# Two of the 24 weight residuals of each expert group computed on GpSimd instead of VectorE

### What is the reference?

```python
def moe_ffn(h, w_router, b_router, w_gate_up, b_gate_up, w_down, b_down):
    ...
    xb = hf[row_tok].reshape(n_blocks, MOE_BLOCK, d)

    def expert_block(args):
        xe, e = args
        gu = xe @ w_gate_up[e] + b_gate_up[e]
        gate, up = jnp.split(gu, 2, axis=-1)
        gate = jnp.minimum(gate, SWIGLU_LIMIT)
        up = jnp.clip(up, -SWIGLU_LIMIT, SWIGLU_LIMIT)
        act = gate * jax.nn.sigmoid(SWIGLU_ALPHA * gate) * (up + 1)
        return act @ w_down[e] + b_down[e]

    yb = lax.map(expert_block, (xb, block_e))
    y_rows = yb.reshape(n_rows, d) * row_w[:, None].astype(yb.dtype)
    return jnp.zeros_like(hf).at[row_tok].add(y_rows).reshape(bsz, s_len, d)
...
        x = x + g1 * (mixed @ w_out[l])
        h2 = rms_norm(x, norm2_w[l]) * (1 + sc2) + sh2
        x = x + g2 * moe_ffn(h2, ...)
```

### Which lines change?

In every group the last two of the four residual pieces of slab 2 (k = 4 to 7) are computed by GpSimd, at the end of its body for the group, that is after it has gathered the next group's tokens and scattered the results of the group before. They count on a semaphore of their own, `wlp_ok`; TensorE waits on it for these two pieces, and the load that takes slab 2's buffer next waits on both semaphores. The operation and its operands are the same.

```diff
--- before.py
+++ after.py
@@ -1345,7 +1345,7 @@
         bhi_ok, bhl_ok, pick_ok = sem("d_bhi_ok"), sem("d_bhl_ok"), sem("d_pick_ok")
         entry_in = [sem(f"d_entry_in{b}") for b in range(2)]
         xg_in = [sem(f"d_xg_in{b}") for b in range(2)]
-        whi_ok, wlo_ok = sem("d_whi_ok"), sem("d_wlo_ok")
+        whi_ok, wlo_ok, wlp_ok = sem("d_whi_ok"), sem("d_wlo_ok"), sem("d_wlp_ok")
         xt_mm = [sem(f"d_xt_mm{b}") for b in range(2)]
         h32_ok = [sem(f"d_h32_ok{b}") for b in range(2)]
         xthi_ok = [sem(f"d_xthi_ok{b}") for b in range(2)]
@@ -1356,9 +1356,16 @@
         y_st = [sem(f"d_y_st{b}") for b in range(2)]
         CRED = 2 * DN
 
+        POOL_SLABS, HALF = (2,), NP // 2
+        own_pieces = [HALF if j in POOL_SLABS else NP for j in range(SLABS)]
+        PER_DVE, PER_POOL = sum(own_pieces), HALF * len(POOL_SLABS)
+
         def split_by_dve(g, j, pieces):
 
-            return NP * (SLABS * (g + 1) + j) + pieces
+            return PER_DVE * (g + 1) + sum(own_pieces[:j]) + pieces
+
+        def split_by_pool(g, j, pieces):
+            return PER_POOL * (g + 1) + HALF * POOL_SLABS.index(j) + pieces
 
         def groups(eng, body, wants_two=True):
 
@@ -1410,7 +1417,9 @@
 
                 def load(e, g, j):
                     gb, jb = (g, j - NRAW) if j >= NRAW else (g - 1, j - NRAW + SLABS)
-                    sp.wait_ge(wlo_ok, split_by_dve(gb, jb, NP))
+                    sp.wait_ge(wlo_ok, split_by_dve(gb, jb, own_pieces[jb]))
+                    if jb in POOL_SLABS:
+                        sp.wait_ge(wlp_ok, split_by_pool(gb, jb, HALF))
                     to = raw[j % NRAW]
                     if j < GU:
                         for h in range(2):
@@ -1434,7 +1443,8 @@
                     for j in range(1, SLABS):
                         load(e, g, j)
 
-                sp.sem_inc(wlo_ok, NP * SLABS)
+                sp.sem_inc(wlo_ok, PER_DVE)
+                sp.sem_inc(wlp_ok, PER_POOL)
                 sp.sem_inc(raw_in[0], 32)
                 sp.wait_ge(xg_in[0], 16)
                 groups(sp, body, wants_two=False)
@@ -1503,6 +1513,12 @@
                         pool.wait_ge(xg_in[b], 16 * (g + 1))
                         pool.wait_ge(xt_mm[b], g + 1)
                         s.settle(pool)
+                    for j in POOL_SLABS:
+                        for q in range(HALF, NP):
+                            part = slice(PIECE * q, PIECE * (q + 1))
+                            pool.wait_ge(whi_ok, NP * (SLABS * g + j) + q + 1)
+                            nc.gpsimd.tensor_tensor(wlo[j % 2][:, part, :], raw[j % NRAW][:, part, :],
+                                                    whi[j % 2][:, part, :].bitcast(F32), ALU.subtract).then_inc(wlp_ok, 1)
 
                 groups(pool, body)
                 g = total(pool)
@@ -1605,6 +1621,8 @@
 
                 def split(g, j, pieces):
                     for q in pieces:
+                        if q >= own_pieces[j % SLABS]:
+                            continue
                         part = slice(PIECE * q, PIECE * (q + 1))
                         dve.wait_ge(whi_ok, NP * (SLABS * g + j) + q + 1)
                         nc.vector.tensor_tensor(wlo[j % 2][:, part, :], raw[j % NRAW][:, part, :],
@@ -1712,7 +1730,10 @@
                     for k in range(KT):
                         if b == 0 and k % PIECE == 0:
                             q = k // PIECE
-                            pe.wait_ge(wlo_ok, split_by_dve(g, j, q + 1))
+                            if q < own_pieces[j]:
+                                pe.wait_ge(wlo_ok, split_by_dve(g, j, q + 1))
+                            else:
+                                pe.wait_ge(wlp_ok, split_by_pool(g, j, q + 1 - HALF))
                         if b == 0 and 1 <= j <= GU and k == (KT - 1 if j < GU else KT // 2):
                             for bb in range(blocks):
                                 turn(g, j - 1, bb, sh)
```

### What did one profiled run look like?

The page is one execution under the profiler, slowest core; times in us unless marked ns, Lnnn a source line. Parts: engine busy times, 40 slices in busy tenths (PEclk is TensorE's granted clock), DMA queues, the critical chain, the costliest instruction groups (busy, mean ns, idle before and its releaser), DMA issues. The chain is left out here.

```text
span 2942.4 us, 39594 instructions
## 1 busy us (share of the span) xinstructions
PE 2586.1 (88%) x11553; PEld 1932.8 (66%) x11554; DVE 1833.1 (62%) x2850; ACT 1429.8 (49%) x2282; POOL 316.8 (11%) x436
## 2 busy tenths in 40 slices
PE   5899959988939999999999999999999999999930
PEld 2688836656827677777766777777667777677720
DVE  1663247664536776755688655755887565875735
ACT  1322114443415756644577544744775464775520
POOL 0121000000130111110011100110111010110100
PEclk9899979897969999999999999999999999999975
DMA  6122033322417877855599665755997575985735
GB/s 204 61 86 80 15 104 107 95 99 66 127 60 247 270 254 247 297 197 177 197 315 340 197 200 176 267 184 191 313 324 241 187 246 192 320 298 198 249 125 232
DMA packets 420767, 572.65 MB, mean 195 GB/s; under 512 B 20722, under 2 KB 319218, under 8 KB 419698
## 3 DMA queue, kind: packets, MB, share of 16 engines
q1 hardware_dynamic: 391906, 496.96, 51.6%
q0 software_dynamic: 20816, 58.33, 5.4%
q10 hardware_dynamic: 8002, 16.80, 1.6%
HBM read 526.93 MB, written 45.12 MB: 194 GB/s over the span
## 5 line engine op out<-in xcount | busy, mean ns | idle before, releaser
L1610 DVE TENSOR_TENSOR d_wlo<-d_raw,d_whi 128x1024 fp32r<-128x1024 f32 x528 | 628.5, 1218 | 100.8 <-ACT d_whi L1531 99.3
L1531 ACT ACTIVATE d_whi<-d_raw 128x1024 fp32r<-128x1024 f32 x528 | 531.0, 1048 | 268.1 <-PE psum L1726 235.9
L1722 PE MATMUL psum<-d_whi,d_xthi 128*128 128x512 f32 x1536 | 630.6, 411 | 18.9 <-DVE d_xtlo L1603 18.9
L1722 PE MATMUL psum<-d_whi,d_xtlo 128*128 128x512 f32 x1536 | 605.2, 394 | 0.0
L1722 PE MATMUL psum<-d_wlo,d_xthi 128*128 128x512 f32 x1536 | 601.0, 391 | 0.0
L1610 DVE TENSOR_TENSOR d_wlo<-slab,d_whi 128x1024 fp32r<-128x1024 f32 x268 | 318.5, 1220 | 131.4 <-ACT d_whi L1531 131.4
L1531 ACT ACTIVATE d_whi<-slab 128x1024 fp32r<-128x1024 f32 x268 | 271.7, 1051 | 210.4 <-PE psum L1726 210.4
L1722 PEld LDWEIGHTS psum<-d_whi,d_xthi 128*128 128x128 f32 x1536 | 289.0, 188 | 114.3 <-issue 63.1
L1722 PE MATMUL psum<-d_whi,d_athi 128*128 128x512 f32 x768 | 314.6, 410 | 21.9 <-DVE d_atlo L1616 21.9
L1722 PEld LDWEIGHTS psum<-d_whi,d_xtlo 128*128 128x128 f32 x1536 | 288.7, 188 | 64.1
L1722 PEld LDWEIGHTS psum<-d_wlo,d_xthi 128*128 128x128 f32 x1536 | 289.7, 189 | 53.6
(11 more groups left out here) (267 smaller groups left out, 3564.4 us busy)
## 6 DMA issues: line engine op xcount, KB each, us to landing
slab<-in_w_gate_up_dram SPq DMA_DIRECT2D x134, 1024.0 KB, 7.6
d_raw<-in_w_gate_up_dram SPq DMA_DIRECT2D x132, 1024.0 KB, 7.7
d_raw<-in_w_down_dram SPq DMA_DIRECT2D x66, 2048.0 KB, 7.8
b_raw<-in_w_ada_dram SPq DMA_DIRECT2D x8, 2048.0 KB, 8.8
e_y<-y_d SPq DMA_DIRECT2D x8, 2048.0 KB, 13.5
slab<-in_w_in_dram SPq DMA_DIRECT2D x12, 1024.0 KB, 5.3
slab<-in_w_ada_dram SPq DMA_DIRECT2D x8, 1024.0 KB, 5.2
a_xin<-in_x_dram ACTq DMA_DIRECT2D x2, 2048.0 KB, 9.0
```

The costliest lines, as they stand in the source:

```text
L1531: nc.scalar.activation(whi[j % 2][:, part, :], raw[j % NRAW][:, part, :], ACT.Copy).then_inc(whi_ok, 1)
L1610: nc.vector.tensor_tensor(wlo[j % 2][:, part, :], raw[j % NRAW][:, part, :], whi[j % 2][:, part, :].bitcast(F32), ALU.subtract).then_inc(w ...
L1722: nc.tensor.matmul(to, m_[b][:, k, :], w_[w][:, k, :], start=(k == 0 and q == 0), stop=False)
```

### What were the times without the change?

| what | value |
|---|---|
| time before, median of 3 | 2944.43 us (2944.06 to 2947.07) |
| profiled execution | 2944.06 us, span 2942.4 us |
| PE busy | 2586.1 us (88%) |
| VectorE (DVE) busy | 1833.1 us (62%) |
| ScalarE (ACT) busy | 1429.8 us (49%) |
| GpSimd (POOL) busy | 316.8 us (11%) |
| residuals on VectorE in the expert stage, 128x1024 | 528 at 1218 ns and 268 at 1220 ns |

### What was expected?

The prediction took TensorE to set the pace in the expert stage, tight only in one-block groups. Late GpSimd residuals cost 23 us, less 4 us for VectorE's relief: about 19 us slower, 2963 us, range 2940 to 2998.

### What happened to the run time?

The kernel now needs 0.58% more time.

The changed kernel takes 2960.99 us (median of 4, 2959.93 to 2965.88) against 2944.24 us before; the ratio is 1.0058, interval 1.0044 to 1.0073. The profiled execution took 2965.88 us, its span 2962.3 us. The page of the changed kernel: busy us of each engine, and the groups that answer to the change (count | busy us, mean ns | idle us before, releaser).

A forecast was written before the change was run, and what follows sets the result against it.

The forecast's parts named there:

- Slower by about 19 us: Whole kernel: 23 us lost in 18 one-block groups, less 4 us credited, gives 2963 us; slower had chance 0.65.
- Only the groups with one block lose: Expert stage: the 18 one-block groups are tight; groups with two blocks have twice the time per slab and lose nothing.
- A subtraction on GpSimd takes 1.9 to 2.85 us, say 2.4: GpSimd's residuals of slab 2: each estimated at 2 to 3 passes of a 0.95 us memset.
- VectorE holds GpSimd by one subtraction, whose last residual then comes 1.3 us after TensorE wants it, 23 us in 18 groups: Slab 2, one-block groups: residual 3, held 1.2 us by VectorE, ends at 1510.4; TensorE wants it at 1509.11.
- small copy: GpSimd's one-element-a-partition copy, 1502.06 to 1503.03, ended just after VectorE's subtraction; taken as GpSimd standing still meanwhile.
- The credit of 4 us: VectorE relieved of 2.4 us a group; of TensorE's 18.1 us sigmoid-product waits only the one behind slab 1 moves: 4 us.
- Nothing for the later load of slab 5: Slab 2's buffer comes free some 3 us later, perhaps delaying slab 5's load a little; nothing added.
- a GpSimd that is never late: Strongest opposing case: GpSimd needs 2 us or less, is not held, both residuals land in time: 2939 us; faster had 0.14.

### Why was the prediction right, and where its steps were not?

**The main cause.** In the 18 expert groups with one block of tokens VectorE has no time to spare: before the change it worked without a wait for 28 of such a group's 42.1 us. It does not gain by handing work to GpSimd, because while GpSimd subtracts two operands from SBUF, the VectorE operations with two inputs in SBUF that fall into this time stand still. Over all groups VectorE gave away 66 residuals, 80 us, and lost 78 us standing, in operations that grew from 425 to 636 ns and from 1220 to 1360 ns in the mean. In a group with one block it was held for 2.9 us for the 2.4 us that it gave away, its activation product reached TensorE late, and the group took 43.1 us instead of 42.1.

One run parts this from the rival, that TensorE waits for residuals which GpSimd delivers late. With GpSimd's subtractions run at full length on the real operands, but with nobody in TensorE waiting for their results, the kernel was 0.65% slower than before (2968.59 against 2948.44 us, interval 0.48% to 0.82%), no less than the change itself (0.58%): the holding makes the loss, not TensorE's wait for GpSimd. The holding costs time only where VectorE is tight: with the change made only in groups with two blocks VectorE stood for 27 us too, but the time was that of before (2947.79 against 2948.44 us): there it has time to spare. The clock has no part in the loss, as its granted value was 1.00 in all the groups with one block, before and after.

VectorE stood, it did not run slower beside GpSimd: its residual of 1.22 us took 3.43 us and ended 1.07 us after GpSimd's subtraction. The Trainium skill states on its page "SBUF — State Buffer", section "Who interferes with whom", that a VectorE instruction with two SBUF inputs contends with a GpSimd instruction that reads SBUF, for a pair of ports that the two engines share. By the same section that pair is an exclusive lock: one instruction has it for its whole length, and the other engine waits. The traces agree with both, by the 3.43 us and by the operations on PSUM that were not lengthened (0.42 us).

**Slower by about 19 us: right, in part by luck.** 2963 us was forecast; it is 2960.99 us, 17 us more than before. The 19 us were 23 us lost to late residuals less 4 us credited for VectorE's relief. Both terms missed, as told below, and the misses nearly cancelled.

**Only the groups with one block lose: right.** They took 17.4 us more in sum, those with two blocks 0.7 us.

**A subtraction on GpSimd takes 1.9 to 2.85 us, say 2.4: right.** It took 2.40 us where nothing stood in its way and 2.72 us in the mean. On the page "GPSIMD Engine Reference", section "Elementwise — side-by-side cycle accounting", the Trainium skill has 4497 ns for an addition of two tensors of 2048 elements; half of that, 2.25 us, is an estimate somewhat below the measured 2.40.

**VectorE holds GpSimd by one subtraction, whose last residual then comes 1.3 us after TensorE wants it, 23 us in 18 groups: the step that failed.** The holding was read off a small copy that ended with a VectorE subtraction, and was put down to one side alone. It goes both ways, by who is first. GpSimd was held, for 0.8 us in a group with one block (its two subtractions took 3.01 and 2.59 us, alone 2.40 each); but its second subtraction came ahead of VectorE's next residual, and VectorE stood for 2.2 us. Residual 3 was late by about 0.5 us in 17 groups, 8.3 us in all, not 23. Most of that wait is hidden: TensorE has to wait for VectorE's product right behind it, and when the wait for GpSimd was taken away, the wait for the product grew from 25.8 to 31.6 us and the 18 groups took 780.0 us as in the change.

**The credit of 4 us: too small.** For the relief only the shorter wait behind slab 1 was credited. With the two residuals computed by nobody the kernel took 2938.68 us against 2947.68, 9 us less (0.33%): the relief also carried on to slab 4, where TensorE's wait for VectorE's residual of the activation fell from 21.9 to 12.6 us. The sum came out near because a cost of 26 us (9 + 17), by another road than was thought, met a larger credit. (For a GpSimd that is never late 2939 us was given; by the credit of 4 us it is 2940.)

**Nothing for the later load of slab 5: right as far as seen.** ScalarE waited for arriving slabs for 0.4 us in the whole stage, before for 0.2 us. The later gather of the next group's tokens does not show either: TensorE waited for gathered tokens once, 32.3 us at the start of the stage, before 32.1 us.

### What carries over to other kernels?

Before work moves from VectorE to GpSimd, count how many of VectorE's operations with two SBUF inputs fall into the run time of a GpSimd operation that reads SBUF: here each was held to the end of GpSimd's instruction, and as that lasted twice as long as VectorE's own (2.40 against 1.22 us), two of them cost VectorE 2.9 us in a group with one block, for a relief of 2.4. One alone cost nothing and brought nothing (2947.19 against 2947.68 us), and where VectorE had time to spare the holding was free. In a profile this shows as a mean that grows (1220 to 1360 ns) and a busy time that does not fall, not as idle time. Compare slab by slab where the next engine waits: the time for which VectorE was held was not regained by another order of its work. With the sigmoid product put ahead of the residual, slab 2 took 6.69 us instead of 7.38, and slab 3 took 8.36 instead of 7.67.

### What did the runs show of the hardware that was not expected?

VectorE's time standing is counted as busy time: the records of single operations run to 3.44 us where they take 1.22 us alone. Operations of VectorE that read PSUM were not lengthened while GpSimd subtracted (0.42 us both times). GpSimd's subtraction of a tile from itself took 1.90 us at best, of two different tiles 2.40 us; the reason stays open (the first also wrote f32, not fp32r; but with the real operands and an f32 result the mean was 2.72 us, as in the change). With the sigmoid product put ahead, TensorE's granted clock fell from 1.00 to 0.55 for some 4 us in six of the 18 groups with one block, after a wait of 1.5 us for VectorE such as other groups had too.
